# Sums of the first 128 tokens put into PSUM in the last expert pair of a hybrid decoder layer

## The chip, the cores and the metric

The kernel runs on one core of one Trainium2 chip. The metric is the device time of one execution in microseconds (us). TensorE (PE) multiplies matrices into PSUM, which has eight banks of 128x512 float32 here; VectorE (DVE), ScalarE (ACT) and GpSimd (POOL) work elementwise; SyncE (SP) issues the DMAs of weights and results. Each engine runs its own instructions in order, and the engines wait for each other by semaphores.

## The reference

One decoder layer on 256 tokens of width 2048, float32 throughout: RMSNorm, attention with sixteen heads, an output projection with residual, then a mixture of experts with residual, and a final RMSNorm. What the change touches is the last two lines:

```python
hid = silu(einsum('td,edf->tef', t, w_gate)) * einsum('td,edf->tef', t, w_up)
y = einsum('tef,efd->td', hid * combine[:, :, None], w_down)      # 16 experts, 2 per token
x = x + y
return x * rsqrt(mean(x * x, axis=-1) + EPS) * final_norm_g
```

## The kernel before

The first half of the span is attention and projections. From about 413 us on the experts run, in eight pairs of two experts. A pair gathers up to 64 tokens of each of its two experts with matmuls against a selection matrix (L1493), multiplies them with the gate and the up weights (L1529, both experts side by side in the 128 columns of the array, 64 each), turns the hidden activations (L1546) and multiplies with the down weights (L1561) into banks 2 to 5. Here `k` runs over four blocks of 128 rows of the down weights; each `k` has eight matmuls (four column blocks `cb` by two experts), and each float32 matmul stands in the trace as two records. The weights, 24 MB a pair, come by DMA into sixteen slots that SP refills when TensorE has used them; the last two slots of a pair come in halves (L437).

ACT and DVE split a pair's result into two parts, `y_hi` (L676) and `y_lo` (L1140), and TensorE gives it back to the token rows with a 0/1 matrix `pickT`: two matmuls (L1458, L1459, the function `scatter`) for each of eight blocks, a block being 128 tokens (`half`) by 512 columns (`cb`). This giving back is done during the next pair, and DVE adds each block from PSUM to the running sums `y_sum` in SBUF (L1119). `y_sum` begins as the residual `x`.

After the last pair comes the tail, the part that the change rewrites. TensorE gives the eight blocks back, first the four of tokens 0 to 127 (half 0), then the four of tokens 128 to 255 (half 1), into banks 0, 1, 6, 7, 2, 3, 4, 5. DVE adds them to `y_sum` (`add_last`, L1172). ACT takes the sums of squares (L694). DVE turns a half's sum of squares into the scale `rs` by a mean (L782), with ACT's square root (L515), a reciprocal and one Newton step (L788 to L794). The result is sum times scale times gain `gfin`: for two column blocks of each half by POOL (times gain, L768) and ACT (times scale, L701), for the others by DVE alone (`finish`, L1176). SP stores the rows in five DMAs (L493) in a written order, each after a wait.

The order on every engine is the order of the source. TensorE runs pairs 0 and 1 as straight code, and pairs 2 to 7 in a loop of three bodies of two pairs; a second pass, for experts with more than 64 tokens, is possible but `n_pass`, computed at L1069, decides it. In the profiled execution there is one pass.

Of the kernel before, what the change touches and what calls it, by code (L numbers as in the profile page):

```python
# [41 lines left out]
CAP = 64  # L42
PAIRS = NE // 2
# [17 lines left out]
SCATTERS = 8  # L61
# [73 lines left out]
def layer(nc, x_in, xT_in, small_in, w_in, w_out, w_gate, w_up, w_down, g_final, out):  # L135
    ctx = ExitStack()
    with ctx:
# [121 lines left out]
        n_pass = sb("n_pass", [1, 1], I32)  # L259

        bank = [ctx.enter_context(nc.psum_tensor(f"bank{i}", [P, 512], F32)) for i in range(8)]

# [65 lines left out]
        FIRST_BANKS = (6, 5)  # L328
        LAST_BANKS = (0, 1, 6, 7, 2, 3, 4, 5)
        LAST_ORDER = [(half, cb) for half in range(HALF) for cb in range(4)]  # L330
        GAINED_FIRST = [(half, cb) for half in range(HALF) for cb in range(2)]
        XT_BANK = {0: 4, 1: 6, 2: 6}
        LAST_XT_BANK = (0, 6)
        OUT_BANKS = {(0, 0): 0, (0, 1): 2, (0, 2): 0, (0, 3): 2, (1, 0): 4, (1, 1): 6, (1, 2): 0, (1, 3): 2}
# [47 lines left out]
        def _(sp):  # L382
# [108 lines left out]
            def store(h, lo, hi):  # L491
                cols = slice(lo * 512, hi * 512)
                sp.dma_start(out[0, h * P:(h + 1) * P, cols], out_rows[:, h, cols]).then_inc(out_stored, 16)  # L493

            sp.wait_ge(out_late, 2)
            store(0, 2, 4)
            for h in range(HALF):
                sp.wait_ge(out_early, 2 * h + 2)
                store(h, 0, 2)
            for cb in (2, 3):  # L500
                sp.wait_ge(out_late, cb + 1)
                store(1, cb, cb + 1)
            sp.wait_ge(out_stored, 16 * 5)


# [1 line left out]
        def _(act):  # L507
# [180 lines left out]
            with act.Fori(1, passes * PAIRS) as q:  # L688
                pair(q)

            def square(n, width, scratch):
                act.wait_ge(scat_moved, passes * (SCATTERS * PAIRS) + n + width // 512)
                h, cb = LAST_ORDER[n]
                nc.scalar.activation(scratch, y_sum[:, h, cb * 512:cb * 512 + width], ACT.Square,  # L694
                                     accum_out=ssq[:, 12 + n:13 + n]).then_inc(squares, 1)

            def scale(n):
                h, cb = GAINED_FIRST[n]
                act.wait_ge(last_scale, h + 1)
# [12 lines left out]
            for n in range(1, 4):  # L712
                scale(n)


# [1 line left out]
        def _(pool):  # L717
# [45 lines left out]
            passes = pool.value_load(n_pass[0:1, 0:1], min_val=1, max_val=T // CAP)  # L763
            pool.wait_ge(gfin_loaded, 16)
            for n, (h, cb) in enumerate(GAINED_FIRST):
                pool.wait_ge(scat_moved, passes * (SCATTERS * PAIRS) + LAST_ORDER.index((h, cb)) + 1)
# [6 lines left out]
        def _(dve):  # L773
# [399 lines left out]

            def finish(h, cb):
                cols = slice(cb * 512, (cb + 1) * 512)
                nc.vector.scalar_tensor_tensor(out=out_rows[:, h, cols], in0=y_sum[:, h, cols], scalar=rs[:, 4, h:h + 1],  # L1176
                                               in1=gfin[:, cols], op0=ALU.mult, op1=ALU.mult).then_inc(out_late, 1)
# [12 lines left out]
            own(nc.vector.tensor_tensor(ssq[:, 22:23], ssq[:, 16:17], ssq[:, 18:19], ALU.add))  # L1190
            dve.wait_ge(squares, HALF + 8 + 5)
            own(nc.vector.tensor_tensor(ssq[:, 21:22], ssq[:, 22:23], ssq[:, 19:20], ALU.add))
            rsqrt(6, ssq[:, 21:22], D, row=4, cols=slice(1, 2))
            dve.sem_inc(last_scale, 1)
            finish(1, 2)
            finish(1, 3)


        @block.tensor
        def _(pe):  # L1200
# [251 lines left out]
            keep_busy(64)  # L1452


            def scatter(dst, half, cb, u=1):

                tokens, cols = picksT[u][:, half * P:(half + 1) * P], slice(cb * 512, (cb + 1) * 512)
                nc.tensor.matmul(dst, tokens, y_hi[:, cols], start=True, stop=False)  # L1458
                nc.tensor.matmul(dst, tokens, y_lo[:, cols], start=False, stop=True).then_inc(scat_full, 1)  # L1459

            def pair(body, u, first=False):

                q = body * 2 + u
                at_once = first and u == 0
# [88 lines left out]
                for k in range(KF):  # L1553
                    s = [landed(2 * (2 * KD // KPS + k) + e) for e in range(2)]
                    for cb in range(4):
                        if k == 0 and cb == 2:
                            pe.wait_ge(scat_moved, SCATTERS * q + 6)
                        for e in range(2):
                            if k == KF - 1 and cb == 2:
                                pe.wait_ge(late_in[e], 16 * (q + 1))  # L1560
                            last = nc.tensor.matmul(bank[2 + cb][e * CAP:(e + 1) * CAP, :],  # L1561
                                                    hidT[:, k, e * CAP:(e + 1) * CAP],
                                                    s[e][:, cb * 512:(cb + 1) * 512],
                                                    start=(k == 0), stop=(k == KF - 1))
# [8 lines left out]
            passes = pe.value_load(n_pass[0:1, 0:1], min_val=1, max_val=T // CAP)  # L1573
# [4 lines left out]
            pairs = passes * PAIRS  # L1578
            for n, (half, cb) in enumerate(LAST_ORDER):
                if half == 0:  # L1580
                    pe.wait_ge(y_moved_dve, Y_BLOCKS * pairs + cb + 1)
                scatter(bank[LAST_BANKS[n]][:, :], half, cb)


# [21 lines left out]
```

## Time and profile before

| | us |
|---|---|
| median of 3 runs (lowest to highest) | 882.28 (881.03 to 883.27) |
| profiled execution, its own time | 883.53 |
| its span in the trace | 881.7 |
| TensorE busy | 850.4 (96%) |
| VectorE busy | 362.4 (41%) |
| ScalarE busy | 278.8 (32%) |
| GpSimd busy | 45.6 (5%) |
| DMA, mean over the span | 319 GB/s |

Times in the trace count from the start of the span. Busy times of engines overlap. The profiled execution took 1.8 us more than its span, which lies around it. The DMA moved about 420 GB/s from 524 us to 860 us, and the last matmul began at 867.56 us.

### The profile page before, as it was taken

How to read it: one execution, taken by the hardware profiler on the slowest of the kernel's cores; microseconds unless marked ns; L12 is line 12 of the kernel's file. 1: busy time of each engine (PE TensorE's matmuls, PEld its weight loads, DVE VectorE, ACT ScalarE, POOL GpSimd, SP SyncE). 2: the span in 40 equal slices, each digit the busy share in tenths (PEclk: the TensorE clock that was granted, in tenths of full speed). 3: DMA queues.
4: the chain of work that ended last, by engine and by line, in shares of the span. 5: the costliest groups of instructions: out<-in, count | busy, mean ns of one | idle time of the engine just before them, and what ended most of it. 6: DMA issues, size and time to landing. Idle time of an engine off the chain costs nothing.

```text
span 881.7 us, 11271 instructions
## 1 busy us (share of the span) xinstructions
PE 850.4 (96%) x4152; PEld 527.5 (60%) x4152; DVE 362.4 (41%) x609; ACT 278.8 (32%) x420; POOL 45.6 (5%) x46
## 2 busy tenths in 40 slices
PE   5999999999999999999999999999999999999993
PEld 4788888888888888886435344353543535434331
DVE  6454664666466457655202131221313223132126
ACT  6564554554554455452004111011110111101104
POOL 1101130012002001000000000000000000000002
PEclk9999999999999999999999999999999999999997
DMA  9985657457545577858799999999999999999993
GB/s 334 385 277 188 193 167 260 143 164 236 171 143 191 191 291 268 333 167 321 287 422 379 390 422 420 417 420 419 422 422 418 422 422 418 421 422 421 421 417 134
DMA packets 67792, 281.28 MB, mean 319 GB/s; under 512 B 4752, under 2 KB 4912, under 8 KB 45104
## 3 DMA queue, kind: packets, MB, share of 16 engines
q1 hardware_dynamic: 66544, 276.63, 80.9%
q0 software_dynamic: 1216, 4.24, 1.6%
q8 instruction: 19, 0.31, 0.1%
q14 instruction: 13, 0.11, 0.0%
HBM read 278.70 MB, written 2.14 MB: 319 GB/s over the span
## 4 chain that ended last, share of the span: by engine, by line
PE 86%; DMA 7%; SPq 3%; DVE 2%; issue 1%; ACT 1%; DVEq 0%; ACTq 0%
PE bank L1529 22%; PE bank L1208 13%; PE bank L1210 13%; PE bank L1209 13%; PE bank L1561 10%; PE bank L1493 6%; DMA extra<-in_w_up 3%; DMA ring<-in_w_down 3%; SPq L430 2%; PE bank L1458 2%; PE bank L1459 1%; PE bank L1258 1%; SPq L437 1%; PE bank L1290 1%; PE bank L1267 1%
## 5 line engine op out<-in xcount | busy, mean ns | idle before, releaser
L801 DVE TENSOR_TENSOR w_lo<-ring,w_hi 128x1024 fp32r<-128x1024 f32 x128 | 164.1, 1286 | 118.6 <-ACT w_hi L527 118.2
L527 ACT ACTIVATE w_hi<-ring 128x1024 fp32r<-128x1024 f32 x128 | 133.7, 1057 | 117.9 <-PE bank L1210 108.5
L1208 PE MATMUL bank<-w_hi,hT_hi 128*128 128x512 f32 x384 | 153.6, 400 | 5.5 <-DVE w_lo L801 5.5
L1210 PE MATMUL bank<-w_hi,hT_lo 128*128 128x512 f32 x384 | 150.8, 393 | 0.0
L1209 PE MATMUL bank<-w_lo,hT_hi 128*128 128x512 f32 x384 | 150.4, 392 | 0.0
L1529 PE MATMUL bank<-ring,xeT 128*64 128x512 f32 x384 | 115.4, 597 | 1.3 <-DMA extra<-in_w_up 0.7
L1529 PE MATMUL bank<-early_a,xeT 128*64 128x512 f32 x256 | 86.9, 597 | 0.3 <-DMA early_a<-in_w_up 0.3
L1208 PEld LDWEIGHTS bank<-w_hi,hT_hi 128*128 128x128 f32 x384 | 72.8, 190 | 21.5 <-issue 7.2
L1529 PE MATMUL bank<-extra,xeT 128*64 128x512 f32 x248 | 83.7, 598 | 1.2 <-DMA extra<-in_w_up 0.7
L1210 PEld LDWEIGHTS bank<-w_hi,hT_lo 128*128 128x128 f32 x384 | 72.6, 189 | 15.7
L1209 PEld LDWEIGHTS bank<-w_lo,hT_hi 128*128 128x128 f32 x384 | 72.9, 190 | 14.6
L1119 DVE TENSOR_TENSOR y_sum<-y_sum,bank 128x512 f32<-128x512 f32 x56 | 36.6, 684 | 77.3 <-PE bank L1459 76.9
L1493 PEld LDWEIGHTS bank<-x 128*128 128x128 f32 x496 | 57.1, 192 | 18.7 <-issue 18.7
L1529 PEld LDWEIGHTS bank<-ring,xeT 128*64 128x64 f32 x384 | 34.2, 137 | 49.3 <-issue 48.5
L1493 PE MATMUL bank<-x 128*128 128x128 f32 x496 | 61.5, 280 | 0.0
L1140 DVE TENSOR_TENSOR y_lo<-bank,y_hi 128x512 fp32r<-128x512 f32 x32 | 22.1, 692 | 92.3 <-ACT y_hi L676 92.1
L1529 PE MATMUL bank<-early_b,xeT 128*64 128x512 f32 x128 | 58.1, 598 | 0.0
L1101 DVE TENSOR_TENSOR xeT<-bank,small 128x512 f32<-128x512 f32 x31 | 21.4, 692 | 88.8 <-PE bank L1493 88.8
L665 ACT ACT_TABLE_LOAD x8 | 10.3, 1283 | 141.8 <-PE bank L1529 141.8
L1561 PE MATMUL bank<-ring,hidT 128*64 128x512 f32 x184 | 53.0, 593 | 1.4 <-DMA ring<-in_w_down 1.4
L676 ACT ACTIVATE y_hi<-bank 128x512 fp32r<-128x512 f32 x32 | 19.1, 597 | 103.4 <-PE bank L1561 103.4
L1208 PE MATMUL bank<-w_hi,oT_hi 128*128 128x512 f32 x128 | 51.2, 400 | 0.3 <-DVE x L931 0.3
(201 smaller groups left out, 935.2 us busy)
## 6 DMA issues: line engine op xcount, KB each, us to landing
ring<-in_w_in SPq DMA_DIRECT2D x47, 1024.0 KB, 5.2
ring<-in_w_gate SPq DMA_DIRECT2D x24, 1024.0 KB, 18.9
ring<-in_w_up SPq DMA_DIRECT2D x24, 1024.0 KB, 20.5
extra<-in_w_up SPq DMA_DIRECT2D x19, 1024.0 KB, 18.9
early_a<-in_w_gate SPq DMA_DIRECT2D x17, 1024.0 KB, 14.8
ring<-in_w_out SPq DMA_DIRECT2D x16, 1024.0 KB, 5.2
early_a<-in_w_up SPq DMA_DIRECT2D x15, 1024.0 KB, 22.5
ring<-in_w_down SPq DMA_DIRECT2D x15, 1024.0 KB, 22.4
```

The source lines that it names most:

```text
L527: nc.scalar.activation(w_hi[:, n % SPLITS, :], ring[:, at, cols], ACT.Copy).then_inc(halves_hi, 1)
L676: nc.scalar.activation(y_hi[:, cb * 512:(cb + 1) * 512], bank[2 + cb][:, :], ACT.Copy).then_inc(y_moved_act, 1)
L801: ins = nc.vector.tensor_tensor(w_lo[:, n % SPLITS, :], ring[:, at, cols], w_hi[:, n % SPLITS, :].bitcast(F32), ALU.subtract)
L1101: nc.vector.tensor_tensor(xeT[:, 4 * c:4 * c + 4, :], bank[GATHER_BANKS[c]][:, :].rearrange("p (k s) -> p k s", k=4), gT[:, 2 * KD + 4 * c ...
L1119: nc.vector.tensor_tensor(part, part, bank[SCATTER_BANKS[n % 4]][:, :], ALU.add).then_inc(scat_moved, 1)
L1140: nc.vector.tensor_tensor(y_lo[:, cols], bank[2 + cb][:, :], y_hi[:, cols].bitcast(F32), ALU.subtract).then_inc(y_moved_dve, 1)
L1208: nc.tensor.matmul(dst, hi, rhs_of(rhs[0]), start=first, stop=False)
L1209: nc.tensor.matmul(dst, hi, rhs_of(rhs[1]), start=False, stop=False)
L1210: return nc.tensor.matmul(dst, lo, rhs_of(rhs[0]), start=False, stop=last)
L1493: last = nc.tensor.matmul(bank[GATHER_BANKS[c]][:, k * P:(k + 1) * P], x_rows(half, kd), pickD[:, half, :], start=(half == 0), stop=(half ...
L1529: last = nc.tensor.matmul(bank[m][e * CAP:(e + 1) * CAP, :], xeT[:, kd, e * CAP:(e + 1) * CAP], s[e][:, k * 512:(k + 1) * 512], start=(kd ...
L1561: last = nc.tensor.matmul(bank[2 + cb][e * CAP:(e + 1) * CAP, :], hidT[:, k, e * CAP:(e + 1) * CAP], s[e][:, cb * 512:(cb + 1) * 512], sta ...
```

## The change

In the last pair, TensorE copies the running sums of half 0 into PSUM by four float32 matmuls with the identity, each 128x512: two after `k` = 0 of the down product, one after `k` = 1, one after `k` = 2. They go into banks 0, 1, 6 and 7, where the four blocks of half 0 are given back afterwards; these matmuls no longer start a new sum but add to what stands there. DVE's four adds of half 0 go away. ACT takes the squares of half 0 straight from PSUM, as four instructions of 512 columns, and DVE finishes all four blocks of half 0 from PSUM. POOL and ACT take three blocks of half 1 (before: two of each half), and DVE finishes the fourth. SP's five stores stand in another order: both of half 0 first. For the last pair to differ, TensorE's loop over bodies is cut in two: bodies 1 and 2, and then the last body by a second loop with its own code. DVE also writes a second number beside `n_pass`.

```diff
@@ pool: with_gain, three blocks of half 1 @@
-        GAINED_FIRST = [(half, cb) for half in range(HALF) for cb in range(2)]
+        GAINED_FIRST = [(1, cb) for cb in range(3)]
...
@@ sync @@
-            sp.wait_ge(out_late, 2)
-            store(0, 2, 4)
-            for h in range(HALF):
-                sp.wait_ge(out_early, 2 * h + 2)
-                store(h, 0, 2)
-            for cb in (2, 3):
-                sp.wait_ge(out_late, cb + 1)
-                store(1, cb, cb + 1)
+            for lo in (0, 2):
+                sp.wait_ge(out_late, lo + 2)
+                store(0, lo, lo + 2)
+            sp.wait_ge(out_early, 2)
+            store(1, 0, 2)
+            sp.wait_ge(out_early, 3)
+            store(1, 2, 3)
+            sp.wait_ge(out_late, 5)
+            store(1, 3, 4)
...
@@ scalar @@
-            square(0, 1024, xeT_rows[:, 0:1024])
-            square(2, 1024, xeT_rows[:, 1024:2048])
+            for n in range(4):
+                square_sum(n, squared[:, n * 512:(n + 1) * 512])
             root(5, slice(0, 1))
-            square(4, 1024, squared[:, 0:1024])
-            square(6, 512, sg[:, :])
-            scale(0)
-            square(7, 512, hid[:, :])
+            square(4, xeT_rows[:, 0:1024])
+            square(6, xeT_rows[:, 1024:2048])
             root(6, slice(1, 2))
-            for n in range(1, 4):
+            act.wait_ge(last_scale, 1)
+            for n in range(len(GAINED_FIRST)):
                 scale(n)
...
@@ vector @@
-                nc.vector.tensor_scalar(n_pass[:, :], cmax[0:1, 5:6], 1.0, None, ALU.add).then_inc(pass_ready, 1)
+                nc.vector.tensor_copy(n_pass[:, 1:2], cmax[0:1, 5:6])
+                nc.vector.tensor_scalar(n_pass[:, 0:1], cmax[0:1, 5:6], 1.0, None, ALU.add).then_inc(pass_ready, 1)
...
-            for n in range(6):
-                add_last(n)
-            dve.wait_ge(squares, HALF + 8 + 2)
-            own(nc.vector.tensor_tensor(ssq[:, 20:21], ssq[:, 12:13], ssq[:, 14:15], ALU.add))
+            add_last(4)
+            add_last(5)
+            dve.wait_ge(squares, HALF + 8 + 4)
+            own(nc.vector.tensor_reduce(ssq[:, 20:21], ssq[:, 12:16], AX.X, ALU.add))
             rsqrt(5, ssq[:, 20:21], D, row=4, cols=slice(0, 1), beside=lambda: add_last(6))
-            dve.sem_inc(last_scale, 1)
             add_last(7)
             dve.wait_ge(gfin_loaded, 16)
-            finish(0, 2)
+            finish(0, 0)
+            finish(0, 1)
+            dve.wait_ge(squares, HALF + 8 + 6)
+            own(nc.vector.tensor_tensor(ssq[:, 21:22], ssq[:, 16:17], ssq[:, 18:19], ALU.add))
+            rsqrt(6, ssq[:, 21:22], D, row=4, cols=slice(1, 2), beside=lambda: finish(0, 2))
+            dve.sem_inc(last_scale, 1)
             finish(0, 3)
-            dve.wait_ge(squares, HALF + 8 + 4)
-            own(nc.vector.tensor_tensor(ssq[:, 22:23], ssq[:, 16:17], ssq[:, 18:19], ALU.add))
-            dve.wait_ge(squares, HALF + 8 + 5)
-            own(nc.vector.tensor_tensor(ssq[:, 21:22], ssq[:, 22:23], ssq[:, 19:20], ALU.add))
-            rsqrt(6, ssq[:, 21:22], D, row=4, cols=slice(1, 2))
-            dve.sem_inc(last_scale, 1)
-            finish(1, 2)
             finish(1, 3)
...
@@ tensor @@
+                    if last_pair and k < 3:
+                        if k == 0:
+                            pe.wait_ge(scat_moved, SCATTERS * (q + 1))
+                        for n in ((0, 1), (2,), (3,))[k]:
+                            nc.tensor.matmul(bank[LAST_BANKS[n]][:, :], ident, y_sum[:, 0, n * 512:(n + 1) * 512],
+                                             start=True, stop=False, skip_group_check=True)
...
-            with pe.Fori(1, passes * (PAIRS // 2)) as body:
+            last_body = more * (PAIRS // 2) + (PAIRS // 2 - 1)
+            with pe.Fori(1, last_body) as body:
                 for u in range(2):
                     pair(body, u)
+            with pe.Fori(last_body, more * (PAIRS // 2) + PAIRS // 2) as body:
+                for u in range(2):
+                    pair(body, u, last_pair=u == 1)
```

TensorE, down product of the second pair of the loop body, from the end of `k` = 0 to the start of `k` = 3 (sizes are those of the output). Before, without a break between the steps `k`:

```order
L1561 MATMUL bank5<-early_a,hidT 64x512
L1561 MATMUL bank5<-early_b,hidT 64x512
L1561 MATMUL bank2<-early_b,hidT 64x512
L1561 MATMUL bank2<-ring,hidT 64x512
...
L1561 MATMUL bank5<-early_b,hidT 64x512
L1561 MATMUL bank5<-ring,hidT 64x512
L1561 MATMUL bank2<-ring,hidT 64x512 x2
```

In the changed kernel, in the second pair of the last body:

```order
L1577 REGISTER_ALU
L1579 MATMUL bank0<-y_sum,small 128x512
L1579 MATMUL bank1<-y_sum,small 128x512
L1567 MATMUL bank2<-early_b,hidT 64x512
...
L1567 MATMUL bank5<-ring,hidT 64x512
L1579 MATMUL bank6<-y_sum,small 128x512
L1567 MATMUL bank2<-ring,hidT 64x512 x2
...
L1567 MATMUL bank5<-ring,hidT 64x512 x2
L1579 MATMUL bank7<-y_sum,small 128x512
L1567 MATMUL bank2<-ring,hidT 64x512 x2
```

The four copies (L1579; `small` holds the identity) now stand between the steps `k`, and everything that TensorE does later stands behind them.

VectorE, the tail, from the last add ahead of the first sum of squares to the first `finish`. Before:

```order
L1172 TENSOR_TENSOR y_sum<-y_sum,bank3 128x512
L1182 TENSOR_TENSOR ssq<-ssq 128x1
L782 TENSOR_SCALAR ms<-ssq 128x1
L1170 REGISTER_ALU
L1172 TENSOR_TENSOR y_sum<-y_sum,bank4 128x512
L788 RECIPROCAL r0<-sd 128x1
L790 SCALAR_TENSOR_TENSOR r1<-r0,ms 128x1
L793 TENSOR_SCALAR r1<-r1 128x1
L794 TENSOR_TENSOR rs<-r0,r1 128x1
L1170 REGISTER_ALU
L1172 TENSOR_TENSOR y_sum<-y_sum,bank5 128x512
L1176 SCALAR_TENSOR_TENSOR x<-y_sum,rs,ring 128x512 x2
```

In the changed kernel, from the same add:

```order
L1179 TENSOR_TENSOR y_sum<-y_sum,bank3 128x512
L1190 TENSOR_REDUCE ssq<-ssq 128x1
L788 TENSOR_SCALAR ms<-ssq 128x1
L1177 REGISTER_ALU
L1179 TENSOR_TENSOR y_sum<-y_sum,bank4 128x512
L794 RECIPROCAL r0<-sd 128x1
L796 SCALAR_TENSOR_TENSOR r1<-r0,ms 128x1
L799 TENSOR_SCALAR r1<-r1 128x1
L800 TENSOR_TENSOR rs<-r0,r1 128x1
L1177 REGISTER_ALU
L1179 TENSOR_TENSOR y_sum<-y_sum,bank5 128x512
L1184 SCALAR_TENSOR_TENSOR x<-bank0,rs,ring 128x512
```

Ahead of this piece five adds stood before and one stands now; within it the sum is a reduction, and the `finish` reads a bank in place of `y_sum`.

## Rows read from the trace of the kernel before

**Rows 1.** The page, chain that ended last: shares of the span by engine.

```profile
PE 86%; DMA 7%; SPq 3%; DVE 2%; issue 1%; ACT 1%; DVEq 0%; ACTq 0%
```

**Rows 2.** Waits of TensorE, 746 to 864 us: us in total, times, longest.

```profile
PE bank L1561 <- DMA ring<-in_w_down: 1.6, 2, 1.4
...
PE bank L1561 <- DMA extra<-in_w_down: 0.2, 1, 0.2
```

**Rows 3.** Timeline, last pair's down product: start, duration, engine, line [idle before].

```profile
847.97 0.61 PE L1561 MATMUL bank<-early_a,hidT 128*64 128x512 f32 x1
...
851.00 0.59 PE L1561 MATMUL bank<-early_a,hidT 128*64 128x512 f32 x1
...
851.82 0.61 PE L1561 MATMUL bank<-early_b,hidT 128*64 128x512 f32 x1 [0.19 <-DMA ring<-in_w_down]
...
856.85 7.09 PE L1561 MATMUL bank<-ring,hidT 128*64 128x512 f32 x32 [1.37 <-DMA ring<-in_w_down]
```

**Rows 4.** Timeline near 411 us: three 128x512 float32 matmuls with the identity.

```profile
411.08 2.82 PE L1364 MATMUL bank<-small 128*128 128x512 f32 x6
...
411.60 0.19 PEld L1364 LDWEIGHTS bank<-small 128*128 128x128 f32 x1 [0.24 <-issue]
```

**Rows 5.** Timeline near 605 us: one block (L1458, L1459) between 64-column matmuls.

```profile
604.70 0.59 PE L1529 MATMUL bank<-extra,xeT 128*64 128x512 f32 x1
...
605.88 0.65 PE L1529 MATMUL bank<-extra,xeT 128*64 128x512 f32 x2
```

**Rows 6.** Timeline of the tail: the fifth block given back.

```profile
865.92 0.39 PE L1458 MATMUL bank<-y_hi,pickT_odd 128*128 128x512 f32 x1
866.16 0.39 PE L1459 MATMUL bank<-y_lo,pickT_odd 128*128 128x512 f32 x1
```

**Rows 7.** Timeline of the tail: VectorE and GpSimd up to the first finish.

```profile
865.49 3.68 DVE L1172 TENSOR_TENSOR y_sum<-y_sum,bank 128x512 f32<-128x512 f32 x6 [0.18 <-issue]
...
866.25 4.98 POOL L768 TENSOR_TENSOR extra<-y_sum,ring 128x512 f32<-128x512 f32 x4 [518.05 <-DVE y_sum L1172]
...
869.18 0.84 DVE L1182 TENSOR_TENSOR ssq<-ssq 128x1 f32<-128x1 f32 x1
870.06 0.15 DVE L782 TENSOR_SCALAR ms<-ssq 128x1 f32<-128x1 f32 x1
...
870.96 0.29 DVE L790 SCALAR_TENSOR_TENSOR r<-r,ms 128x1 f32<-128x1 f32 x1
...
871.47 0.16 DVE L794 TENSOR_TENSOR rs<-r 128x1 f32<-128x1 f32 x1
871.87 0.69 DVE L1172 TENSOR_TENSOR y_sum<-y_sum,bank 128x512 f32<-128x512 f32 x1 [0.24 <-DVE rs L794]
```

**Rows 8.** Line L801 on VectorE, 124 to 133 us: ns min/median/max.

```profile
L801 DVE TENSOR_TENSOR w_lo<-ring,w_hi x3: 1211/2152/2998, 126.8 to 132.2; 128x1024 fp32r<-128x1024 f32 x3
```

**Rows 9.** Timeline of GpSimd, 126 to 133 us.

```profile
126.56 4.59 POOL L744 TENSOR_TENSOR bias<-windows,heads_rows 128x512 f32<-128x512 f32 x2
```

**Rows 10.** Timeline of the tail: VectorE and ScalarE in its second part.

```profile
871.39 0.61 ACT L694 ACTIVATE sg<-y_sum 128x512 f32<-128x512 f32 x1
...
872.47 1.41 DVE L1176 SCALAR_TENSOR_TENSOR x<-y_sum,rs,ring 128x512 f32<-128x512 f32 x2
...
873.80 0.15 DVE L1190 TENSOR_TENSOR ssq<-ssq 128x1 f32<-128x1 f32 x1
...
874.87 0.22 DVE L790 SCALAR_TENSOR_TENSOR r<-r,ms 128x1 f32<-128x1 f32 x1
...
875.56 1.33 ACT L701 ACTIVATE x<-extra,rs 128x512 f32<-128x512 f32 x2 [0.38 <-DVEq L1194]
```

**Rows 11.** Timeline of SyncE: issues of the last three of the five stores.

```profile
876.92 1.64 SPq L493 DMA_DIRECT2D out<-x  x3
```

**Rows 12.** Windows: stretch, length, busy us of five engines, clock, DMA share, GB/s.

```profile
524.00:580.00 56.00, 56.00 (x283) 24.46 (x284) 14.43 (x28) 6.87 (x10) 0.00 (x0) 1.00 1.01 420
...
878.00:879.00 1.00, 0.00 (x0) 0.00 (x0) 0.00 (x0) 0.00 (x0) 0.00 (x0) 0.50 1.01 406
```

More of the change, by code:

```diff
@@ L258, in layer @@
         slot_weight = sb("slot_weight", [P, 1])
-        n_pass = sb("n_pass", [1, 1], I32)
+        n_pass = sb("n_pass", [1, 2], I32)
         bank = [ctx.enter_context(nc.psum_tensor(f"bank{i}", [P, 512], F32)) for i in range(8)]
@@ L689, in _, with square_sum, square @@
                 pair(q)
-            def square(n, width, scratch):
-                act.wait_ge(scat_moved, passes * (SCATTERS * PAIRS) + n + width // 512)
+            def square_sum(n, scratch):
+                act.wait_ge(scat_full, passes * (SCATTERS * PAIRS) + n + 1)
+                nc.scalar.activation(scratch, bank[LAST_BANKS[n]][:, :], ACT.Square,
+                                     accum_out=ssq[:, 12 + n:13 + n]).then_inc(squares, 1)
+            def square(n, scratch):
+                act.wait_ge(scat_moved, passes * (SCATTERS * PAIRS) + n - 4 + 2)
                 h, cb = LAST_ORDER[n]
-                nc.scalar.activation(scratch, y_sum[:, h, cb * 512:cb * 512 + width], ACT.Square,
+                nc.scalar.activation(scratch, y_sum[:, h, cb * 512:cb * 512 + 1024], ACT.Square,
                                      accum_out=ssq[:, 12 + n:13 + n]).then_inc(squares, 1)
@@ L698, in scale @@
                 h, cb = GAINED_FIRST[n]
-                act.wait_ge(last_scale, h + 1)
                 act.wait_ge(gained, n + 1)
@@ L765, in _ @@
             for n, (h, cb) in enumerate(GAINED_FIRST):
-                pool.wait_ge(scat_moved, passes * (SCATTERS * PAIRS) + LAST_ORDER.index((h, cb)) + 1)
+                pool.wait_ge(scat_moved, passes * (SCATTERS * PAIRS) + cb + 1)
                 cols = slice(cb * 512, (cb + 1) * 512)
@@ L1175, in finish @@
                 cols = slice(cb * 512, (cb + 1) * 512)
-                nc.vector.scalar_tensor_tensor(out=out_rows[:, h, cols], in0=y_sum[:, h, cols], scalar=rs[:, 4, h:h + 1],
+                total = bank[LAST_BANKS[cb]][:, :] if h == 0 else y_sum[:, h, cols]
+                nc.vector.scalar_tensor_tensor(out=out_rows[:, h, cols], in0=total, scalar=rs[:, 4, h:h + 1],
                                                in1=gfin[:, cols], op0=ALU.mult, op1=ALU.mult).then_inc(out_late, 1)
-            for n in range(6):
-                add_last(n)
-            dve.wait_ge(squares, HALF + 8 + 2)
-            own(nc.vector.tensor_tensor(ssq[:, 20:21], ssq[:, 12:13], ssq[:, 14:15], ALU.add))
+            add_last(4)
+            add_last(5)
+            dve.wait_ge(squares, HALF + 8 + 4)
+            own(nc.vector.tensor_reduce(ssq[:, 20:21], ssq[:, 12:16], AX.X, ALU.add))
             rsqrt(5, ssq[:, 20:21], D, row=4, cols=slice(0, 1), beside=lambda: add_last(6))
-            dve.sem_inc(last_scale, 1)
             add_last(7)
             dve.wait_ge(gfin_loaded, 16)
-            finish(0, 2)
-            finish(0, 3)
-            dve.wait_ge(squares, HALF + 8 + 4)
-            own(nc.vector.tensor_tensor(ssq[:, 22:23], ssq[:, 16:17], ssq[:, 18:19], ALU.add))
-            dve.wait_ge(squares, HALF + 8 + 5)
-            own(nc.vector.tensor_tensor(ssq[:, 21:22], ssq[:, 22:23], ssq[:, 19:20], ALU.add))
-            rsqrt(6, ssq[:, 21:22], D, row=4, cols=slice(1, 2))
-            dve.sem_inc(last_scale, 1)
-            finish(1, 2)
+            finish(0, 0)
[4 more added lines that the diff above has]
+            dve.sem_inc(last_scale, 1)
+            finish(0, 3)
             finish(1, 3)
@@ L1452, in _, with scatter, pair @@
             keep_busy(64)
-            def scatter(dst, half, cb, u=1):
+            def scatter(dst, half, cb, u=1, onto=False):
                 tokens, cols = picksT[u][:, half * P:(half + 1) * P], slice(cb * 512, (cb + 1) * 512)
-                nc.tensor.matmul(dst, tokens, y_hi[:, cols], start=True, stop=False)
-                nc.tensor.matmul(dst, tokens, y_lo[:, cols], start=False, stop=True).then_inc(scat_full, 1)
-            def pair(body, u, first=False):
+                nc.tensor.matmul(dst, tokens, y_hi[:, cols], start=not onto, stop=False, skip_group_check=onto)
+                nc.tensor.matmul(dst, tokens, y_lo[:, cols], start=False, stop=True,
+                                 skip_group_check=onto).then_inc(scat_full, 1)
+            def pair(body, u, first=False, last_pair=False):
                 q = body * 2 + u
@@ L1572, in _ @@
             pe.wait_ge(pass_ready, 1)
-            passes = pe.value_load(n_pass[0:1, 0:1], min_val=1, max_val=T // CAP)
-            with pe.Fori(1, passes * (PAIRS // 2)) as body:
+            more = pe.value_load(n_pass[0:1, 1:2], min_val=0, max_val=T // CAP - 1)
+            last_body = more * (PAIRS // 2) + (PAIRS // 2 - 1)
+            with pe.Fori(1, last_body) as body:
                 for u in range(2):
                     pair(body, u)
-            pairs = passes * PAIRS
+            with pe.Fori(last_body, more * (PAIRS // 2) + PAIRS // 2) as body:
+                for u in range(2):
+                    pair(body, u, last_pair=u == 1)
+            pairs = more * PAIRS + PAIRS
             for n, (half, cb) in enumerate(LAST_ORDER):
@@ L1581, in _ @@
                     pe.wait_ge(y_moved_dve, Y_BLOCKS * pairs + cb + 1)
-                scatter(bank[LAST_BANKS[n]][:, :], half, cb)
+                scatter(bank[LAST_BANKS[n]][:, :], half, cb, onto=half == 0)
 def kernel(**inputs):
```

## The prediction

> **What bounds the kernel now.** I read the chain that ended last, then TensorE's waits in the last two pairs, then the timeline of the last down product and of the tail. The chain is 86% TensorE and 7% DMA [rows 1]. From 524 to 580 us, which holds the first entry into loop code, TensorE is busy without a break [rows 12]; only from 746 us on does it wait for weights, in six groups that sum to 5.9 us (the first and the last are shown) [rows 2]. So the end of the last pair is set by weights that land late and by the matmuls behind them, and the end of the kernel by the tail after those.
>
> In the last down product the reader is to see two gaps. Step `k` = 0 starts at 847.97 and its eighth couple of records at 851.00, so a couple takes 0.43 and a step 8 x 0.43 = 3.46; it could be followed at 851.43, but `k` = 1 starts at 851.82. `k` = 2 then waits 1.37 for its weights and starts at 856.85, and `k` = 3 follows without a gap (32 records in 7.09), at about 860.3 [rows 3]. In all there is about 0.39 + 1.4 = 1.8 us of idle TensorE ahead of `k` = 2, and none behind it.
>
> **TensorE's four copies.** The nearest row is the identity matmul of 128x512 in float32 near 411 us: two records each, six records in 2.82, the second record of the first 0.52 after its start and the others 0.43 apart [rows 4]. That makes 0.86 each, 3.44 for four. They also break the run of couples of 64-column matmuls. What a break costs shows where one block is given back: from the last couple at 604.70 to the next at 605.88 is 1.18 [rows 5], of which 0.43 is the couple and 2 x 0.23 the two matmuls (865.92 to 866.16, one after the other [rows 6]), so 0.29 is the break. Two copies after `k` = 0 thus cost 2 x 0.86 + 0.29 = 2.01, a single one 1.15.
>
> Set into the timeline: `k` = 1 starts at 851.43 + 2.01 = 853.44, `k` = 2 at 853.44 + 3.46 + 1.15 = 858.05, and `k` = 3 at 858.05 + 3.46 + 1.15 = 862.66, in place of 860.3. The waits for weights are used up as cover: the weights of `k` = 2 let it start at 856.85, before 858.05. **TensorE's end comes 2.4 us later**, and y_hi, y_lo and the giving back all stand behind it. From below: without any break cost it would be 3 x 0.29 less, 1.5; from above, with 0.09 more for the first record of each of three runs [rows 4], 2.6. I take 2.4, since the break of [rows 5] is the same switch of array shapes. The new wait ahead of the first copy is for DVE's adds of this pair, which lie before the down product and are long done.
>
> **The loop cut in two.** TensorE enters loop code at 524 us without a gap [rows 12], and all its waits from 746 us on are for DMA [rows 2]. I take nothing. If entering the new loop stalled TensorE, the waits of the last two pairs would hide it, up to 5.9 - 1.8 = 4.1 us, as 1.8 is taken by the copies. The second number beside `n_pass` is one DVE instruction on one element, of the size of 0.15 [rows 7], in pair 0, where DVE waits for TensorE: nothing.
>
> **The tail, in the clock of before** (all of it then lies 2.4 later). Removed are four adds of half 0, which DVE did from 865.49 at 0.60 apart [rows 7]. Now its first add is the fifth block's, and that block is complete only at 866.16 + 0.39 = 866.55 [rows 6]. The adds end at 867.26 and 867.87. ACT's squares from PSUM, 0.61 each by [rows 10], keep pace with the blocks, which come 0.46 apart up to 866.1, and end by 867.2, so they don't hold DVE. The sum, then the mean, come at about 868.1, where before the mean came at 870.06. That is 2 us gained, and now comes what takes it back.
>
> POOL's products [rows 7] now start with the fifth block: 867.34, and at 4.98 / 4 = 1.25 each they run to 868.59, 869.84, 871.09. In the trace before, a DVE instruction with two inputs in SBUF does not get through while POOL works. L1182, one element per partition, took 0.84 and ended as POOL's third product ended; L1190, the same instruction when POOL was idle, took 0.15 [rows 10]. L790 took 0.29 to the end of POOL's fourth product (866.25 + 4.98 = 871.23) against 0.22 later. L801 took up to 3.0 in place of 1.2 [rows 8] while POOL ran from 126.56 to 131.15 [rows 9]. Instructions with one input in PSUM, the adds, kept their 0.69 [rows 7]. The sum of squares is now a reduction with one input and should pass. But the Newton step has two such instructions: L790 at 868.1 + 0.9 = 869.0, held until 869.84, and L794 at about 870.1, held until 871.09. So `rs` of half 0 is ready at about 871.1; before it was ready at 871.63. **Of the 2 us, 0.5 is left.**
>
> The Trainium skill, SBUF — State Buffer, section Who interferes with whom, says that a DVE instruction with two SBUF inputs contends with a GpSimd instruction that reads SBUF, and that the one that comes second is blocked until the other is done, while a reduction or an instruction with one SBUF input never is. By that rule both steps are held, which is the sum here; if only the first were held, as in the trace before, where one of the two was, `rs` would be ready near 870.3 and the end 0.8 sooner.
>
> From there: the last add at 871.33 in place of 871.87, the first `finish` at 871.93 in place of 872.47. From the first `finish` to L790 of the second scale it was 874.87 - 872.47 = 2.40 [rows 10]; now it is one sum less (0.18) and a `finish` beside the root more (0.28): 2.50, so L790 at 874.43. By then POOL is done, and nothing holds it. `finish(0, 3)` follows as L1176 did, 0.75 later, and takes 0.75: 875.93. ACT's three scales start 0.69 behind L790, at 875.12, and end at 876.45 (two, 1.33) and about 877.1.
>
> The stores are bound by the transfers. Before, the last three stores, 1 MB in all, were issued from 876.92 [rows 11] and ran at 406 GB/s [rows 12], 1.29 per 512 KB: 876.92 + 2 x 1.29 = 879.50, with the same latency behind. Now the store behind `finish(0, 3)` goes at 875.95 and 1.5 MB are left: 875.95 + 3 x 1.29 = 879.82. The order of the stores leaves half a megabyte more for the end than before. **The tail is 0.3 longer.**
>
> **Sum.** 2.4 + 0.3 = 2.7 us. The profiled execution becomes 883.53 + 2.7 = 886.2 (span 881.7 + 2.7 = 884.4). It was 1.25 above the median of the runs, so against that median I say 882.28 + 2.7 = 885.0.
>
> **Rivals.**
> *The blocking does not recur* (not slower by 0.3%). POOL's products and the Newton steps miss each other, or a one-element step slips in between two products. Then `rs` of half 0 is ready at 869.65, 1.45 earlier than in my sum, the second store goes at 874.5, and the tail is 1.1 shorter than before: 2.4 - 1.1 = +1.3, 883.6. For it: L794 was not held before, it came 0.24 after POOL's last product. Against it: L1182, L790 and L801. It decides from the point at which L790 starts later than POOL's last product ends.
> *The copies are better hidden.* Either the break costs nothing, or the weights of `k` = 2 land later than in this execution, so that the wait of 1.37 was a lucky low: 1.5 + 0.3 = +1.8, 884.1. With weights 1.2 us later the copies before `k` = 2 would be wholly covered and only the last would show, 1.15 + 0.3 = +1.5. For it: the one profiled execution was slower than the median. Against it: the DMA ran evenly at its rate.
> *The new loop stalls TensorE* beyond the 4.1 us of cover. A stall of 5.5 would add 1.4: 886.4. For it: that code has never run when it is entered. Against it: the first entry into loop code, at pair 2, shows no gap [rows 12].
> *Both of the first two*: 1.5 - 1.1 = +0.4, 882.7.
>
> **How the numbers follow.** My forecast has a chance of 0.50 (884.2 to 885.8), the first rival 0.20, the second 0.15, the third 0.05, both together 0.06, something else that gains (the stores overlapping better) 0.04. A measurement of this kernel can tell 0.3%, 2.65 us, from no change, and that line lies at 884.93, within the forecast's own range: half of its 0.50, all of the third rival and 0.13 for the other cases with an error of the tail upward give 0.43 for slower. Faster by 0.3% would need the copies free and 2.6 us from a tail that gives at most 1.1: 0.03. The rest, 0.54, is within 0.3%. The range runs from both first rivals together, 882.9, to the forecast with the upper bound of the copies (0.2) and 1.4 of a stall or of stores that queue, 886.6.
>
> **What would show it.** In the changed profile: eight records of the copies at 0.43 apart; `k` = 3 of the last pair without a wait, and the waits ahead of `k` = 1 and `k` = 2 gone; the first block given back 2 us and more after 863.86. In the tail, L796 and L800 of the first scale (the Newton step) of 0.8 us each, ending as POOL's second and third products end, and the reduction short. Three stores issued back to back at the end with the DMA full. I am wrong if TensorE still waits for weights at `k` = 2, if the Newton steps are short, or if a gap stands at the start of the last body.

## The result and the profile after

| | before | changed |
|---|---|---|
| median, us | 882.60 (6 runs, 881.03 to 883.27) | 886.35 (6 runs, 885.17 to 886.75) |
| profiled execution, own time | 883.53 | 886.05 |
| its span | 881.7 | 884.2 |
| TensorE busy | 850.4 | 854.7 |

The changed kernel is slower: ratio 1.0042, 95% interval 1.0031 to 1.0053, which is 3.7 us. Measured again beside other kernels it was 1.0039 (1.0027 to 1.0052), a median of 886.43. The prediction was 885.0, with 0.43 for slower by over 0.3%. The two first profiles differ by 2.5 us, the medians by 3.7 (the profiled execution of before lay 0.9 above its median, that of the changed kernel 0.3 below); that gap is what most of the experiments are about.

The chain that ended last, shares of the span by engine, on the page of the changed kernel (before: [rows 1]):

```profile
PE 89%; DMA 7%; DVE 2%; ACT 1%; issue 1%; SPq 0%; ACTq 0%; DVEq 0%
```

TensorE's waits from 746 to 866 us (us in total, times, longest), the lines that answer to [rows 2]:

```profile
PE bank L1535 <- DMA extra<-in_w_up: 1.6, 2, 0.9
PE bank L1567 <- DMA early_a<-in_w_down: 1.2, 1, 1.2
PE bank L1535 <- DMA early_a<-in_w_up: 0.8, 2, 0.6
PE bank L1567 <- DMA extra<-in_w_down: 0.2, 1, 0.2
PE bank L1535 <- DMA ring<-in_w_gate: 0.2, 1, 0.2
```

The wait for the last down weights, 1.6 before, is gone. The same place in order of time (chain that ended last: start, us, what), to be held against [rows 3]:

```profile
847.84 3.62 PE bank L1567 x16
851.46 1.91 PE bank L1579 x4
853.37 3.58 PE bank L1567 x16
856.96 1.06 PE bank L1579 x2
858.01 3.58 PE bank L1567 x16
861.60 1.06 PE bank L1579 x2
862.65 3.58 PE bank L1567 x16
```

L1567 is the down product, L1579 the copies. They stand where they were expected, with no idle time left around them, and the giving back starts 2.3 us later than before: 866.17 against 863.86. In the timelines its first matmul is, before and, below it, changed:

```profile
863.86 0.50 PE L1458 MATMUL bank<-y_hi,pickT_odd 128*128 128x512 f32 x1
```

```profile
866.17 0.50 PE L1463 MATMUL bank<-y_hi,pickT_odd 128*128 128x512 f32 x1
```

Then the tail, in the timeline of VectorE, GpSimd and SyncE, against [rows 7] and [rows 11]:

```profile
868.93 1.29 DVE L1179 TENSOR_TENSOR y_sum<-y_sum,bank 128x512 f32<-128x512 f32 x2 [1.29 <-PE bank L1464]
870.13 0.15 DVE L1190 TENSOR_REDUCE ssq<-ssq 128x1 f32<-128x4 f32 x1
870.31 0.15 DVE L788 TENSOR_SCALAR ms<-ssq 128x1 f32<-128x1 f32 x1
870.41 0.69 DVE L1179 TENSOR_TENSOR y_sum<-y_sum,bank 128x512 f32<-128x512 f32 x1
871.02 0.16 DVE L794 RECIPROCAL r<-sd 128x1 f32<-128x1 f32 x1
871.21 1.00 DVE L796 SCALAR_TENSOR_TENSOR r<-r,ms 128x1 f32<-128x1 f32 x1
872.24 0.15 DVE L799 TENSOR_SCALAR r<-r 128x1 f32<-128x1 f32 x1
872.43 0.99 DVE L800 TENSOR_TENSOR rs<-r 128x1 f32<-128x1 f32 x1
...
869.69 3.72 POOL L774 TENSOR_TENSOR extra<-y_sum,ring 128x512 f32<-128x512 f32 x3 [521.89 <-DVE y_sum L1179]
...
878.11 0.85 SPq L493 DMA_DIRECT2D out<-x  x2
```

The reader is to see the two long instructions on one element per partition, L796 and L800. POOL's three products end at about 870.93, 872.19 and 873.41 (the first two take 2.50 together, all three 3.72); L796 ends at 872.21 and L800 at 873.42, each with a product. The DMA by stretch shows the stores at the end, against [rows 12]:

```profile
878.00:879.00 1.00, 0.00 (x0) 0.00 (x0) 0.74 (x2) 1.00 (x2) 0.00 (x0) 0.50 0.07 29
879.00:880.00 1.00, 0.00 (x0) 0.00 (x0) 0.00 (x0) 0.21 (x1) 0.00 (x0) 0.50 1.02 414
880.00:881.00 1.00, 0.00 (x0) 0.00 (x0) 0.00 (x0) 0.00 (x0) 0.00 (x0) 0.50 0.99 397
881.00:882.00 1.00, 0.00 (x0) 0.00 (x0) 0.00 (x0) 0.00 (x0) 0.00 (x0) 0.50 1.00 383
882.00:883.00 1.00, 0.00 (x0) 0.00 (x0) 0.00 (x0) 0.00 (x0) 0.00 (x0) 0.50 0.93 350
```

1.5 MB leave in one piece of four microseconds behind the store issued at 878.11.

### The profile page after: what moved, and what is told of

The parts are those of the page before. It is cut to its first block, busy times and chain, and to the rows that moved or that the text cites. A ratio compares the mean times of both kernels' runs of the same rounds, so it can differ in the third digit from the quotient of the medians.

```text
span 884.2 us, 11275 instructions
## 1 busy us (share of the span) xinstructions
PE 854.7 (97%) x4160; PEld 527.9 (60%) x4160; DVE 362.1 (41%) x606; ACT 278.3 (31%) x421; POOL 44.4 (5%) x45
## 4 chain that ended last, share of the span: by engine, by line
PE 89%; DMA 7%; DVE 2%; ACT 1%; issue 1%; SPq 0%; ACTq 0%; DVEq 0%
PE bank L1535 22%; PE bank L1213 13%; PE bank L1215 13%; PE bank L1214 13%; PE bank L1567 12%; PE bank L1499 6%; DMA early_a<-in_w_up 3%; DMA early_a<-in_w_down 3%; PE bank L1463 2%; PE bank L1464 1%; PE bank L1263 1%; PE bank L1295 1%; PE bank L1272 1%; DMA ring<-in_w_in 1%; PE bank L1280 1%
## 5 line engine op out<-in xcount | busy, mean ns | idle before, releaser
L1567 PE MATMUL bank<-ring,hidT 128*64 128x512 f32 x184 | 53.2, 594 | 0.0
```

## The experiments

Every run was compared with runs of the kernel before on the same chip in the same session; their medians were 882.91, 882.95 and 882.94 us in the three sessions.

### Where the 3.7 us come from

**The kernel before, a second profile.** No edit.

> The kernel before, once more, for a second look at the waits of the last down product. Measured: the change costs 3.75 us in the medians but only 2.5 in the two profiled executions. Theory A (the cover was large by chance in the first profile of before): here the idle of TensorE ahead of k = 1 and k = 2 sums to about 0.8 us instead of 1.8, and the span is about 1 us shorter than 881.7. Rival B (the extra lies in the changed kernel's code, its second loop above all): the idle is 1.8 us again and the span is near 881.7.

Measured: 884.6 us, span 882.8. The wait for the last down weights was again 1.5 in total, 1.4 the longest; only it all lay 1.0 later. Theory A fell: the cover was not a lucky one (in the six traces with one loop the longest of these waits is 1.3 to 1.4). The line of the chain at which `k` = 2 starts, here and, below it, in the first profile of before:

```profile
857.87 7.09 PE bank L1561 x32
```

```profile
856.85 7.09 PE bank L1561 x32
```

So single profiles of one kernel differ by a microsecond in when the last weights land, and a comparison of two such profiles is no better than that.

**The loop cut in two, nothing else.**

```diff
+                nc.vector.tensor_copy(n_pass[:, 1:2], cmax[0:1, 5:6])
...
-            passes = pe.value_load(n_pass[0:1, 0:1], min_val=1, max_val=T // CAP)
-            with pe.Fori(1, passes * (PAIRS // 2)) as body:
+            more = pe.value_load(n_pass[0:1, 1:2], min_val=0, max_val=T // CAP - 1)
+            last_body = more * (PAIRS // 2) + (PAIRS // 2 - 1)
+            with pe.Fori(1, last_body) as body:
                 for u in range(2):
                     pair(body, u)
...
+            with pe.Fori(last_body, more * (PAIRS // 2) + PAIRS // 2) as body:
+                for u in range(2):
+                    pair(body, u, last_pair=u == 1)
```

> The kernel before with TensorE's loop cut in two and the second number beside n_pass, nothing else. Theory (an entry into new loop code costs nothing): +0.0 us, within 0.3 of before, and no gap of TensorE at the start of the last body, near 746 us. Rival (the new loop stalls TensorE): +1 us or more, with a gap there and fewer waits for DMA behind it.

Measured: 884.03 us, ratio 1.0010 (1.0001 to 1.0019). So the cut costs about 1 us, against my theory. Not as the rival had it: TensorE shows no wait at the start of the last body, which in this profile is at 746.34 after 7.09 us of down product without a break (chain, from 739.25):

```profile
739.25 7.09 PE bank L1562 x32
746.34 3.77 PE bank L1494 x32
...
858.85 7.09 PE bank L1562 x32
```

What is later is the start of `k` = 2, 858.85, and ahead of it stands a wait for weights as before.

**The cut loop and the copies, with the tail of before.**

```diff
+                    if last_pair and k < 3:
+                        if k == 0:
+                            pe.wait_ge(scat_moved, SCATTERS * (q + 1))
+                        for n in ((0, 1), (2,), (3,))[k]:
+                            nc.tensor.matmul(bank[LAST_BANKS[n]][:, :], ident, y_sum[:, 0, n * 512:(n + 1) * 512],
+                                             start=True, stop=True)
```

> The cut loop and the four copies with the identity, but the tail of before: the copies land in their banks, and giving back starts new sums over them, so they are only cost. Theory of the prediction: +2.4 us in the end of the down product and in the time, if the weights leave 1.8 us of idle; with theory A of the second look at before (cover of 0.8 in a typical execution) +3.4. Rival (copies better hidden): +1.8 or less.

Measured: 886.66 us (five runs), ratio 1.0043 (1.0029 to 1.0057): 2.6 us in the medians above the cut loop alone. The interval alone leaves about 1.2 us on either side, and the cut loop's has its own 0.8, so the medians can't tell 2.4 from 3.4 nor from 1.8. The traces can. From the start of the last down product to the first block given back it is 18.4 us in all four traces with copies (866.28 - 847.92 in this one), and 15.8 to 15.9 in nine of the ten without them, so 2.5 for the copies. The tenth, of the new tail without the copies, has 16.7, as it waited 1.07 ahead of `k` = 1, where the others without copies waited 0.2.

**The new tail without the copies.**

```diff
-                        for n in ((0, 1), (2,), (3,))[k]:
-                            nc.tensor.matmul(bank[LAST_BANKS[n]][:, :], ident, y_sum[:, 0, n * 512:(n + 1) * 512],
-                                             start=True, stop=False, skip_group_check=True)
...
-                scatter(bank[LAST_BANKS[n]][:, :], half, cb, onto=half == 0)
+                scatter(bank[LAST_BANKS[n]][:, :], half, cb)
```

> The changed kernel without the four copies: the blocks of half 0 start new sums in their banks, so the running sums of tokens 0 to 127 are left out of the result; all of the new tail stands. Theory of the prediction: +0.3 us against before, with the Newton steps of the first scale held to 1.0 us each by POOL. Rival (what exceeds the prediction lies in the tail): +1.3 us or more. A tail that gains 1 us would speak against both.

Measured: 884.38 us, ratio 1.0013 (1.0004 to 1.0022), which is 0.35 us in the medians above the cut loop alone, since this kernel has the cut too. L796 and L800 took 1.00 each. The tail costs the 0.3 of the prediction, within what can be told. The kernel leaves the running sums of half 0 out of its result.

**The changed kernel again**, in the second session.

> The changed kernel once more, on the chip of the runs beside it. From the parts measured apart (cut loop +1.1 in the medians, copies +2.6 on top of it, new tail +0.35): +4.0 us against before. If the parts did not add (the cut loop hidden by the copies), +3.

Measured: 886.43 us, ratio 1.0039 (1.0027 to 1.0052), +3.5. The parts measured apart sum to 4.1 in the medians. The interval, 2.4 to 4.6 us, holds that sum, and also the +3 of a cut loop partly hidden by the copies; which of the two it is can't be told.

### What about the cut loop costs

**The loop cut in three**; the edit is against the loop cut in two.

```diff
-            with pe.Fori(1, last_body) as body:
+            with pe.Fori(1, 2) as body:
+                for u in range(2):
+                    pair(body, u)
+            with pe.Fori(2, last_body) as body:
```

> The kernel before with TensorE's loop cut in three, so that each of its three bodies has its own code; one more copy of the body than with the loop cut in two, which measured +1.1 in the medians (four more packets of 16 KB on the instruction queue, 23 in place of 19). Theory C (the code costs where it is fetched: these packets travel while the DMA engines are full with weights, and hold up the weights): 27 packets, and about +2.2 us against before, with no gap of TensorE at the entries into the bodies. Rival D (the second number beside n_pass, or the changed form of the loop's bounds, costs once): +1.1, as with the loop cut in two.

Measured: 883.96 us, ratio 1.0011 (1.0002 to 1.0019), the same as with the loop cut in two, though the packets on the instruction queue went up again. The DMA queues of before, of the loop in two and of the loop in three (packets, MB, share of 16 engines):

```profile
q8 instruction: 19, 0.31, 0.1%
```

```profile
q8 instruction: 23, 0.38, 0.2%
```

```profile
q8 instruction: 28, 0.46, 0.2%
```

Theory C, a cost that grows with the packets wherever they travel, would have given 2.2 and fell. That left rival D, a cost that comes once; the next two take it apart.

**The second number only**, and **the bound from the number, but one loop**, which has the second number too.

```diff
+                nc.vector.tensor_copy(n_pass[:, 1:2], cmax[0:1, 5:6])
```

> The kernel before with only the second number beside n_pass, which VectorE writes in pair 0 and nobody reads. If this one instruction (or the shift of everything behind it on VectorE) is what costs 1 us in the kernels with the cut loop: +1.0. Theory C' (a second copy of the loop's code costs once, as it lies ahead of where the DMA is full): 0.0.

```diff
-            passes = pe.value_load(n_pass[0:1, 0:1], min_val=1, max_val=T // CAP)
-            with pe.Fori(1, passes * (PAIRS // 2)) as body:
+            more = pe.value_load(n_pass[0:1, 1:2], min_val=0, max_val=T // CAP - 1)
+            with pe.Fori(1, more * (PAIRS // 2) + PAIRS // 2) as body:
```

> The second number, and TensorE's loop bound computed from it, but one loop with one copy of the body. If the form of the bound or the read of the number costs: +1.0. Theory C' (only the second copy of the code costs): 0.0.

Measured: 882.49 and 882.93 us, both with a ratio of 0.9998 (0.9989 to 1.0007, and 0.9989 to 1.0006). Neither shows a cost, and the intervals end at 0.6 us above before; rival D fell too.

**The loop cut in two, again**, beside these two.

> The loop cut in two and nothing else, again, beside the two runs that take this edit apart: +1.0 us as in the first measurement (1.0010, interval 1.0001 to 1.0019). If it is 0 here, the first was chance and the loop is free, as predicted.

Measured: 883.91 us, ratio 1.0015 (1.0006 to 1.0023). The cost is real, and it comes with the second copy of the body's code, once, and not measurably again with a third. It is no stall of TensorE. From the first gather of the last body to the start of `k` = 2, both read from the chain that ended last, the profiles give:

| kernel | last body starts | `k` = 2 starts | between |
|---|---|---|---|
| before | 745.86 | 856.85 | 110.99 |
| before, second profile | 745.66 | 857.87 | 112.21 |
| second number only | 744.76 | 855.54 | 110.78 |
| bound from the number | 745.05 | 857.15 | 112.10 |
| before, Newton in PSUM | 744.71 | 855.68 | 110.97 |
| the same, four pieces | 744.69 | 856.63 | 111.94 |
| loop in two | 746.34 | 858.85 | 112.51 |
| loop in two, again | 744.85 | 856.61 | 111.76 |
| loop in three | 744.30 | 856.73 | 112.43 |
| loop in two, new tail | 746.15 | 858.47 | 112.32 |

(The two kernels of the fifth and sixth row are the last two of this document; only their tails differ from before.) The six with one copy of the body have a mean of 111.5, the four with more of 112.3, 0.8 later, in a stretch in which the DMA is full and TensorE waits for it. That the weights land later is argued from a table whose single values scatter by more than 1. Up to the start of `k` = 0, to which the four kernels with copies can be added, the means are 102.6 for the six with one copy and 102.9 for the eight with more, too close to be told apart.

What the traces do show is when the code travels. The DMA queues from 746 to 858 us, with one loop (bound from the number) and, below it, with the loop in two:

```profile
q1 hardware_dynamic: 6993, 47.08, 101.4%
```

```profile
q1 hardware_dynamic: 6883, 46.94, 101.1%
q8 instruction: 5, 0.08, 0.3%
```

The eight traces with a cut loop have four or five packets on the instruction queue in this stretch, and 46.93 to 46.96 MB on the queue of the weights (q1); the six with one loop have none, and 47.05 to 47.09 MB. The weights fall 0.13 MB behind, which is 0.3 us at 420 GB/s. That is a part of the 1.0 us; the rest was not found. The loop in three has four more packets from 635 to 746 us, where its TensorE waits for no weights:

```profile
q8 instruction: 4, 0.07, 0.2%
```

So packets that cost only where TensorE waits for weights would fit all these runs. No run tests that.

### Whether POOL holds the Newton steps

**The changed kernel with the mean and the Newton error in PSUM.**

```diff
-                nc.scalar.activation(sd[:, cols], ms[:, cols], ACT.Sqrt).then_inc(sd_ready, 1)
+                mean = bank[2][:, 0:2] if k >= 5 else ms
+                nc.scalar.activation(sd[:, cols], mean[:, cols], ACT.Sqrt).then_inc(sd_ready, 1)
...
-                nc.vector.tensor_scalar(ms[:, cols], sums, 1.0 / width, EPS, ALU.mult, ALU.add).then_inc(ms_ready, 1)
+                mean, err = (bank[2][:, 0:2], bank[2][:, 2:4]) if k >= 5 else (ms, r1)
+                nc.vector.tensor_scalar(mean[:, cols], sums, 1.0 / width, EPS, ALU.mult, ALU.add).then_inc(ms_ready, 1)
...
-                    last = nc.vector.scalar_tensor_tensor(out=r1[:, c:c + 1], in0=r0[:, c:c + 1], scalar=r0[:, c:c + 1],
-                                                          in1=ms[:, c:c + 1], op0=ALU.mult, op1=ALU.mult)
+                    last = nc.vector.scalar_tensor_tensor(out=err[:, c:c + 1], in0=r0[:, c:c + 1], scalar=r0[:, c:c + 1],
+                                                          in1=mean[:, c:c + 1], op0=ALU.mult, op1=ALU.mult)
```

> The changed kernel with the mean and the Newton error of the two last scales in PSUM (bank 2, free by then), so that no instruction of the Newton step has two inputs in SBUF; POOL is as it was. Theory (POOL holds them): L796 and L800 of the first scale fall from 1.00 and 0.99 to about 0.22 and 0.16, and the time by 1.4 us, the first scale being 1.45 earlier and the stores behind it by as much. Rival (the two long instructions have another cause, as the wait for a result just written): they stay at 1.0 and the time is that of the changed kernel.

Measured: 884.28 us against 886.43 for the changed kernel in the same session, ratio to before 1.0022 (1.0012 to 1.0031). That is 1.5 us by the ratios and 2.2 by the medians. The timeline of VectorE and GpSimd:

```profile
870.30 0.22 DVE L798 SCALAR_TENSOR_TENSOR bank<-r,bank 128x1 f32<-128x1 f32 x1
870.56 0.17 DVE L801 TENSOR_SCALAR bank<-bank 128x1 f32<-128x1 f32 x1
870.76 0.15 DVE L802 TENSOR_TENSOR rs<-r,bank 128x1 f32<-128x1 f32 x1
...
868.79 3.74 POOL L775 TENSOR_TENSOR extra<-y_sum,ring 128x512 f32<-128x512 f32 x3 [522.09 <-DVE y_sum L1181]
```

The same three operations, in the middle of POOL's products, now take 0.22, 0.17 and 0.15. Nothing has changed but where the mean and the Newton error lie, so that no operation reads two inputs from SBUF; the last one still writes to SBUF, and is short. POOL held them; the rival falls. From the first block given back (865.27) the scale is ready 5.6 us later and the span ends 16.4 later, against 7.25 and 18.0 in the changed kernel: 1.6 gained, where 1.4 was expected, and a tail 1.4 shorter than that of before.

**The kernel before with the same move**, and its first sum of squares as a reduction.

```diff
-            own(nc.vector.tensor_tensor(ssq[:, 20:21], ssq[:, 12:13], ssq[:, 14:15], ALU.add))
+            own(nc.vector.tensor_reduce(ssq[:, 20:21], ssq[:, 12:16:2], AX.X, ALU.add))
```

> The kernel before with the same move (bank 0) and its first sum of squares, L1182, as a reduction with one input. Theory: L1182 falls from 0.84 to 0.15 and L790 from 0.29 to 0.22, and the time by 0.75 us. Rival (other cause): no change.

Measured: 882.52 us, ratio 0.9994 (0.9985 to 1.0003): the sign that was expected, but not told from zero. From the first block given back to the end of the span it was 17.1 us in the trace (879.8 - 862.70) against 17.84, which is the 0.75 expected. Its rows:

```profile
868.01 0.15 DVE L1184 TENSOR_REDUCE ssq<-ssq 128x1 f32<-128x2 f32 x1
...
869.10 0.22 DVE L792 SCALAR_TENSOR_TENSOR bank<-r,bank 128x1 f32<-128x1 f32 x1
```

0.84 became 0.15 by the reduction, and 0.29 became 0.22 by the move.

**The same, with the last 1 MB stored in four pieces.**

```diff
-            for h in range(HALF):
-                sp.wait_ge(out_early, 2 * h + 2)
-                store(h, 0, 2)
-            for cb in (2, 3):
-                sp.wait_ge(out_late, cb + 1)
-                store(1, cb, cb + 1)
-            sp.wait_ge(out_stored, 16 * 5)
+            sp.wait_ge(out_early, 2)
+            store(0, 0, 2)
+            for n in range(2):
+                sp.wait_ge(out_early, 3 + n)
+                store(1, n, n + 1)
+                sp.wait_ge(out_late, 3 + n)
+                store(1, 2 + n, 3 + n)
+            sp.wait_ge(out_stored, 16 * 6)
```

> The kernel before with its last two scales' Newton step in PSUM and the first sum of squares as a reduction (0.75 us by the trace, 0.43 in the medians when measured alone), and with the last 1 MB stored in four pieces of 256 KB, each as soon as its block is done, in place of one of 512 and two of 256. The first of them can go 0.7 us earlier than the 512 KB store did, and the DMA stood idle for 0.4 us ahead of that: another 0.4. Together -1.1 us against before. If the fixed cost of one more store eats it: -0.7.

Measured: 881.90 us, ratio 0.9991 (0.9982 to 1.0000), 1.0 us below before in the medians, as expected; the interval just reaches one. It has the lowest median of this study, some 4 us below the changed kernel, but can't be told from the kernel with five stores. In the traces the four pieces gave less than the 0.4 expected: the tail took 17.0 us (880.6 - 863.64) against 17.1 without them. The issues of the last four stores, from 875.34, and the DMA without the hole that stood ahead of the last megabyte before:

```profile
875.34 1.92 SPq L493 DMA_DIRECT2D out<-x  x4
```

```profile
875.00:876.00 1.00, 0.00 (x0) 0.00 (x0) 1.00 (x2) 0.93 (x2) 0.00 (x0) 0.50 1.04 418
876.00:877.00 1.00, 0.00 (x0) 0.00 (x0) 0.06 (x1) 0.00 (x0) 0.00 (x0) 0.50 0.97 375
877.00:878.00 1.00, 0.00 (x0) 0.00 (x0) 0.00 (x0) 0.00 (x0) 0.00 (x0) 0.50 1.01 369
```

The hole in the kernel before:

```profile
877.00:878.00 1.00, 0.00 (x0) 0.00 (x0) 0.04 (x1) 0.00 (x0) 0.00 (x0) 0.50 0.61 246
```

## Why the prediction was right and where it missed

- **TensorE's four copies, 2.4 us.** Right. `k` = 3 was to start at 862.66 and started at 862.65; single copies were to cost 1.15 and cost 858.01 - 853.37 - 3.46 = 1.18, the pair 2.01 and cost 853.37 - 847.84 - 3.46 = 2.07. That the start came out to 0.01 is luck: the step began 0.13 earlier than in the profile of before, and the copies cost 0.12 more than forecast. The waits for weights were used up as cover, and were gone in the profile after. Over all traces the copies cost 2.5, in the medians 2.6 on top of the cut loop.
- **The loop cut in two, nothing.** This is the step that failed. I looked for a stall of TensorE at the entry, found no reason for one, and there was none. But the second copy of the body costs 1.0 us all the same (884.03 and 883.91 in two measurements). The 4.1 us of waits for weights that I counted as cover for a stall did not hide it: the waits after 746 us sum to 7.0 on average in the four traces with a cut loop and no copies, against 6.2 in the six with one loop. In part the weights fall behind, 0.3 us by the bytes moved; how the other 0.7 comes about stays open. Where the time is set by the weights' landing, a change that leaves TensorE's order alone can still move it. The other part of this term, the second number, did cost nothing (0.9998).
- **The tail, +0.3 us.** Right, and by its own steps. From the first block given back to the scale of half 0 it was 873.42 - 866.17 = 7.25 against 871.63 - 863.86 = 7.77 before: 0.52 sooner, and I had said 0.5 of 2. The Newton steps ended with POOL's second and third products, and took 1.0 each where I had said 0.8; the reduction passed, at 0.15. The second store came 11.94 after the first block where I had said 12.09. To the end of the span it was 884.2 - 866.17 = 18.03 against 17.84: +0.2.
- **The rule of the Trainium skill** (SBUF — State Buffer, Who interferes with whom), by which both Newton steps would be held and the reduction would not: the trace agrees, with 1.00, 0.99 and 0.15, and so does the move to PSUM.
- **The rivals.** That the blocking would not recur did not happen. That the copies would be better hidden did not either; the second profile of before showed the same waits, and all four traces with copies the same 18.4 us. The stall at the new loop had the right edit and the wrong mechanism, and its price, which began only past 4.1 us of cover, was no price for what happened. Both of the first two together were summed to 882.7, while the range was begun at 882.9; nothing hangs on it.
- **The sum.** 2.4 + 0.3 = 2.7 was forecast, 3.7 measured; a difference of 1.0 is what the cut loop cost when measured alone. The median came out 1.35 above the 885.0, since the median of before was also 0.3 higher over six runs than the 882.28 of the three on which the forecast stood. The profiled execution, forecast at 886.2, took 886.05, but that is luck, as one execution of either kernel scatters by as much as the cut loop costs. The forecast's own range, up to 885.8, missed the 886.35; the whole range, up to 886.6, held it, because a stall had been allowed for in it, and there was none.

## What to carry to other kernels

Work saved on an engine that has slack at the end is not worth work added on the one that sets the end: here four DVE adds (2.4 us) were traded for 3.4 us of TensorE, and about 1.5 of the 2 us that the tail gained went again where GpSimd held up VectorE. Before moving work in a tail, look at which VectorE instructions have both inputs in SBUF while GpSimd runs; one input moved to PSUM shortened the tail of the changed kernel by 1.6 us, and in the kernel before a sum of two numbers written as a reduction gave 0.7. When a loop is cut in two to treat its last turn apart, measure the cut alone.

## What the runs showed of the hardware that I had not expected

A second copy of a loop body on TensorE cost 1.0 us with no gap on TensorE at its entry, a third copy cost nothing more that could be measured (1.0011 against 1.0010 and 1.0015), and neither the number read nor the form of the bound had a part in it (0.9998 twice). Its packets on the instruction queue were 23 and 28 in place of 19; with the second copy four or five of them travel from 746 to 858 us, where TensorE waits for weights, and the weights fall 0.3 us behind there. Why the second copy costs 1.0 and the third nothing more stays open.
